# A four-layer decoder trunk on eight cores: row transposes by DMA in five of nine blocks, weight loads spread over a layer, and the last block in another order

## The chip, the cores and the metric

The program runs on the eight cores of one Trainium2 chip. Each core takes one prompt sequence of 2048 rows and 16 of the 128 sample sequences (8 rows each, 128 rows together), and holds all weights one after the other. No data passes between cores. The metric is the device time in microseconds of the slowest core.

## What is computed

Four layers, even and odd in turn, each with an RMS norm ahead and one behind:

```python
def even_layer(x, hist_a, hist_b, start_pos, pre_g, post_g, w_in, w_out, conv_w, pool_w, pool_scale):
    h = rms_norm(x, pre_g)
    z = jnp.einsum("btd,de->bte", h, w_in)              # 1024 -> 6 x 512
    zb, zc, zh, ga, p, gb = jnp.split(z, 6, axis=-1)
    ya, new_a = short_conv_mixer(zb, zc, zh, ga, hist_a, conv_w)        # 3 taps, times silu(ga)
    yb, new_b = multiscale_pool_mixer(p, gb, hist_b, pool_w, pool_scale, start_pos)
    o = jnp.einsum("bte,ed->btd", jnp.concatenate([ya, yb], axis=-1), w_out)
    return x + rms_norm(o, post_g), new_a, new_b

def odd_layer(x, hist_d, pre_g, post_g, w_in, w_out, ln_g, ln_b, w_s, b_s, dw_w, dw_b, cln_g, cln_b):
    h = rms_norm(x, pre_g)
    z = jnp.einsum("btd,de->bte", h, w_in)
    u, v, gc, za, zb, gd = jnp.split(z, 6, axis=-1)
    yc, vn = chunk_sgu_mixer(u, v, gc, ln_g, ln_b, w_s, b_s)            # u * (tril(W) LN(v) + b) * silu(gc)
    yd, new_d = conformer_conv_mixer(za, zb, gd, hist_d, dw_w, dw_b, cln_g, cln_b)
    #  silu(LN(conv31(za * sigmoid(zb)) + dw_b)) * silu(gd)
    o = jnp.einsum("bte,ed->btd", jnp.concatenate([yc, yd], axis=-1), w_out)
    return x + rms_norm(o, post_g), new_d, vn
```

## The kernel before

A layer is nine blocks: 0 to 3 are prompt rows in 256s, 4 is the sample rows (128), 5 to 8 the rest of the prompt. The 36 blocks (`steps`, number `si`) run one after the other; `st.nx` and `st.prev` are the blocks behind and ahead. Even layers are the layers 0 and 2, odd ones 1 and 3; "even" and "odd" block stand for a block of such a layer.

Every engine has its own program, written out by hand for all blocks in order, and the engines wait on counting semaphores: `S.h.up(key)` raises one, `S.h.at(key)` names the value at which that piece is done. So an engine's order is exactly the order of the code, and a wait holds all that is written behind it.

A block's rows pass three stages. ScalarE squares the rows in XT (`pre_square`), GpSimd takes the power (`pre`), DVE writes the normed rows as bf16 into HB (`h_rows`), and TensorE transposes them, eight 128 x 128 pieces for a tile of 128 rows, into HT (`h_turn`), from where ScalarE copies them to H (`h_evac`). This is done for the next block while the present one is multiplied. Then come six projections of 512 columns from H (`inproj`; `v_rows` for v), into three PSUM buffers of U that go round in the order of `PESEQ`. Their results pass through ScalarE and DVE to YB. The output projection of a block (`outproj`, 32 matmuls in two tiles O0 and O1) is written inside the next block; then ScalarE squares it (`post_square`), GpSimd takes the power (`post`), and DVE scales it and adds it to XT (`post_rows`), which SyncE stores and loads again three blocks later.

In an odd block the convolution needs its rows from XEB shifted by one to three places in four partition groups of BIG, four DMAs inside SBUF (`shifted`, L1146). Its result gets its bias on ScalarE (L663), is cast on DVE (L905), and TensorE takes the mean over the channels (`ln_mean`, L406). DVE takes the mean off (`ln_center`), ScalarE squares (`ln_square`), TensorE sums (`ln_var`), ScalarE copies (`ln_dev`), GpSimd takes the power (`ln_pow`, L1026 and L1029), TensorE spreads it over the partitions (`ln_bcast`, L427), DVE scales (`ln_scale`, L723), ScalarE takes the silu (`ln_silu`, L550) and DVE multiplies with the gate (`y_d`, L732). The part behind `ln_var` lies in the next block.

The weights pass through RING, 12 slots of one chunk (1024 x 512, read as f32 and written as bf16 by a DMA of GpSimd); a layer has eight chunks, six for the input and two for the output projection, and a slot is free when the last block of the layer has used it. `load_chunk(n)` waits for that and issues.

## Time and profile before

| | us |
|---|---|
| median of three runs (lowest, highest) | 1272.09 (1210.25, 1381.07) |
| the profiled execution, its time | 1221.6 |
| its span on the slowest core, number 6 | 1220.6 |
| spans of the eight cores | 1199.9 to 1220.6 |
| TensorE busy | 1111.8 |
| DVE, ScalarE, GpSimd busy | 707.1, 475.7, 175.0 |
| mean granted TensorE clock, share of full | 0.965 on core 6 |

The profile is of one execution. Busy times of engines overlap. A number in brackets behind a row of the time line is the idle time of the engine just before it, with what ended it. The granted clock has two levels, 2.4 GHz (1.0) and 1.2 GHz (0.5).

### The profile page before, as it was taken

To read this page: it belongs to the slowest core of one execution; us is meant where nothing else is said; L and a number is where in the kernel's file an instruction comes from. 1 tells how busy PE (TensorE), PEld (TensorE's weight loads), DVE (VectorE), ACT (ScalarE), POOL (GpSimd) and SP (SyncE) were. 2 spreads that over 40 slices of the span, in tenths; PEclk is the share of its full clock that TensorE was granted. 3 is DMA by queue.
4 is the path that set the end of the run, shared out by engine and by line. 5 is a ranking of instruction groups with operands and counts; after the bars stand their busy time and mean duration, and the time that the engine had idled before them with its cause. 6 is when DMAs were issued, how large, how long until landed. Compare 5 with 4: busy or idle time off the path is not lost.

```text
span 1220.6 us, 28053 instructions; the slowest of 8 cores (1199.9 to 1220.6 us)
## 1 busy us (share of the span) xinstructions
PE 1111.8 (91%) x10996; PEld 857.8 (70%) x11032; DVE 707.1 (58%) x1041; ACT 475.7 (39%) x761; POOL 175.0 (14%) x334
## 2 busy tenths in 40 slices
PE   3599989999899987999889999999989998799994
PEld 2477777777667765777667777777767776577772
DVE  3377876765445453555466677677635555455544
ACT  2233343343334442445443434333334434245432
POOL 2022110112111110111211213011211111011110
PEclk9799999999899997999999999999989999899997
DMA  9968841228992555234799233212693444724221
GB/s 162 177 148 145 181 141 35 70 89 129 212 222 71 123 141 147 77 109 122 126 178 169 75 96 119 91 64 86 100 208 85 107 133 110 179 75 109 75 70 41
DMA packets 71298, 146.41 MB, mean 120 GB/s; under 512 B 7264, under 2 KB 40928, under 8 KB 71136
## 3 DMA queue, kind: packets, MB, share of 16 engines
q1 hardware_dynamic: 37600, 110.80, 31.5%
q0 software_dynamic: 33568, 33.82, 21.1%
q8 instruction: 89, 1.46, 0.5%
q14 instruction: 41, 0.34, 0.1%
HBM read 115.57 MB, written 40.50 MB: 128 GB/s over the span
## 4 chain that ended last, share of the span: by engine, by line
PE 72%; DMA 11%; DVE 5%; ACT 4%; issue 4%; POOL 2%; SPq 1%; ACTq 0%; DVEq 0%; POOLq 0%
PE U L311 46%; PE U L341 13%; PE U L396 5%; DMA BIG<-XEB 5%; DMA RING<-w_in 3%; PE U L321 3%; PE HT L355 2%; SPq L1146 1%; DMA y_p<-XT 1%; DVE U L704 1%; ACT HB L504 1%; DMA XT<-y_p 1%; ACT BIG L550 1%; DMA XT<-xp 1%; DVE XT L707 1%
## 5 line engine op out<-in xcount | busy, mean ns | idle before, releaser
L311 PE MATMUL U<-H,RING 128*128 128x256 bf16 (+1 forms) x6336 | 689.9, 270 | 17.1 <-DMA RING<-w_in 8.0
L311 PEld LDWEIGHTS U<-H,RING 128*128 128x128 bf16 x6336 | 594.5, 99 | 90.2 <-issue 20.5
L341 PE MATMUL U<-RING,YB 128*128 128x512 bf16 x1070 | 241.7, 384 | 10.8 <-DVE YB L732 10.0
L341 PEld LDWEIGHTS U<-RING,YB 128*128 128x128 bf16 x1088 | 107.3, 99 | 139.6 <-issue 18.8
L704 DVE SCALAR_TENSOR_TENSOR U<-U,SM,GPOST 128x1024 f32<-128x1024 f32 x68 | 87.8, 1291 | 59.7 <-POOL SM L1009 59.2
L492 ACT ACTIVATE H<-HT 128x1024 bf16<-128x1024 bf16 x68 | 69.7, 1026 | 90.4 <-PE HT L355 90.4
L694 DVE SCALAR_TENSOR_TENSOR HB<-XT,SM,GPRE 128x1024 bf16<-128x1024 f32 x68 | 84.5, 1282 | 28.3 <-POOL SM L998 28.3
L521 ACT ACTIVATE T<-U 128x1024 bf16<-128x1024 f32 x68 | 69.5, 1021 | 70.5 <-PE U L341 67.6
L995 POOL TENSOR_SCALAR SM<-SM 128x2 f32<-128x2 f32 (+1 forms) x36 | 8.8, 243 | 609.5 <-ACT HB L504 609.5
L396 PE MATMUL U<-BIG,WP 128*32 128x256 bf16 (+1 forms) x2304 | 70.9, 287 | 23.4 <-DMA BIG<-XEB 21.0
L707 DVE TENSOR_TENSOR XT<-XT,U 128x1024 f32<-128x1024 f32 x68 | 83.1, 1222 | 7.1
L396 PEld LDWEIGHTS U<-BIG,WP 128*32 128x32 bf16 x2304 | 63.0, 105 | 32.1 <-issue 29.2
L504 ACT ACTIVATE HB<-XT 128x1024 bf16<-128x1024 f32 x68 | 71.0, 1045 | 27.4 <-DMA XT<-y_p 16.7
L355 PE MATMUL HT<-IDB,HB 128*128 128x128 bf16 x544 | 43.4, 224 | 37.1 <-DVE HB L694 30.8
L826 DVE SCALAR_TENSOR_TENSOR T<-BIG,PAR,T 128x256 f32<-128x256 f32 (+1 forms) x144 | 56.5, 465 | 28.9 <-ACT T L580 28.9
L355 PEld LDWEIGHTS HT<-IDB,HB 128*128 128x128 bf16 x544 | 35.2, 100 | 49.0 <-issue 45.6
L321 PE MATMUL U<-RING,H 128*128 128x512 bf16 x254 | 59.6, 387 | 7.9 <-DVE T L880 7.1
L874 DVE SCALAR_TENSOR_TENSOR XEB<-T,U 128x1024 bf16<-128x1024 f32 (+1 forms) x18 | 21.0, 1165 | 67.2 <-ACT T L621 67.2
L580 ACT ACTIVATE T<-BIG,PAR 128x256 f32<-128x256 f32 (+1 forms) x72 | 29.9, 485 | 74.6 <-DVE BIG L812 74.6
L621 ACT ACTIVATE T<-U 128x1024 f32<-128x1024 f32 (+1 forms) x18 | 17.5, 973 | 101.5 <-PE U L311 97.4
L321 PEld LDWEIGHTS U<-RING,H 128*128 128x128 bf16 x272 | 26.9, 99 | 36.0 <-issue 8.7
L663 ACT ACTIVATE BIG<-U,PAR 128x256 f32<-128x256 f32 (+1 forms) x72 | 27.3, 462 | 59.9 <-PE U L396 59.9
(88 smaller groups left out, 864.4 us busy)
## 6 DMA issues: line engine op xcount, KB each, us to landing
y_p<-XT SPq DMA_DIRECT2D x64, 512.0 KB, 3.6
RING<-w_in POOLq DMA_DIRECT2D x24, 1024.0 KB, 26.5
XT<-y_p SPq DMA_DIRECT2D x48, 512.0 KB, 5.0
BIG<-XEB SPq DMA_DIRECT2D x64, 287.0 KB, 5.2
XT<-xp SPq DMA_DIRECT2D x16, 512.0 KB, 5.4
RING<-w_out POOLq DMA_DIRECT2D x8, 1024.0 KB, 40.0
BIG<-XEB SPq DMA_DIRECT2D x8, 608.0 KB, 10.8
GPRE<-norm_pre SPq DMA_DIRECT2D x4, 512.0 KB, 7.4
```

Source lines behind the costliest of these rows:

```text
L311: ins = pe.matmul(u4(st, name)[:, g, :], lhsT=RING[:, slot(st, c), k, g * 128:(g + 1) * 128], rhs=H[:, st.si % 2, k, 0:st.n], start=(k == ...
L321: ins = pe.matmul(un(st, "v")[:, ti * 512:(ti + 1) * 512], lhsT=H[:, st.si % 2, k, ti * 128:(ti + 1) * 128], rhs=RING[:, slot(st, 3), k, : ...
L341: ins = pe.matmul(un(st, name)[:, hf * 512:(hf + 1) * 512], lhsT=YB[:, k, ti * 128:(ti + 1) * 128], rhs=RING[:, slot(st, 6 + hf), k, :], s ...
L355: ins = pe.transpose(out=HT[:, k, :], in_=HB[:, ti, k * 128:(k + 1) * 128], identity=IDB[:, :])
L396: ins = pe.matmul(u4(st, "conv")[32 * j:32 * j + 32, J, :], lhsT=WP4[:, m_, q, :], rhs=rhs, start=(m_ == 0), stop=(m_ == 7), tile_position ...
L492: return a.activation(out=out, in_=in_, func=AF.Copy)
L504: a.activation(out=HB[:, ti, :], in_=XT[:, q % NX, :], func=AF.Square, scale=1.0 / 32.0, accum_out=MSP[:, ti:ti + 1]).then_inc(*S.msp.up(( ...
L521: a.activation(out=YSQ[:, :], in_=un(st, "out%d" % ti), func=AF.Square, scale=1.0 / 32.0, accum_out=MSO[:, ti:ti + 1]).then_inc(*S.mso.up( ...
L694: v.scalar_tensor_tensor(out=HB[:, ti, :], in0=XT[:, q % NX, :], scalar=RSP[:, ti:ti + 1], in1=GPRE[:, :], op0=ALU.mult, op1=ALU.mult).the ...
L704: v.scalar_tensor_tensor(out=o, in0=o, scalar=RSO[:, ti:ti + 1], in1=GPOST[:, :], op0=ALU.mult, op1=ALU.mult).then_inc(*S.og.up((st.si, ti)))
L707: v.tensor_tensor(out=x, in0=x, in1=o, op=ALU.add).then_inc(*S.xn.up((st.si, ti)))
L826: v.scalar_tensor_tensor(out=Y3[:, g], in0=SX[:, g, :, k:k + T], scalar=CAW[:, i, k, g:g + 1], in1=Y3[:, g], op0=ALU.mult, op1=ALU.add).th ...
```

## The change

Four things are changed.

The rows of the blocks 2, 3, 6, 7 and 8 of each layer (`dma_turn`) are transposed from HB to H by DMAs that ScalarE issues (`h_dma`), two a block, behind `post_square` of the block ahead; `h_turn` and `h_evac` leave these blocks out. The others keep TensorE's transposes.

The chunks of weights: four are issued in the last block of a layer as before, and the other four one each in the blocks 2, 5, 6 and 7.

The last block of the last layer has its own order: u and the convolution are done ahead of the previous block's output projection, whose second tile has `ln_bcast` between its halves (`halfway`); the scale, the silu and the product with the gate are done in two halves of 128 rows, and the product is written to the free half of H (`y_in`).

In an even block, `ln_scale` of the block ahead stands before the pooling sums and not behind them. That is one block, the first of layer 2.

```diff
-         "odd": ("za", "zb", "gc", "v", "O0", "O1", "conv", "u", "gd", "mix"),
+         "odd last": ("za", "zb", "gc", "v", "u", "conv", "gd", "mix", "O0", "O1"),
...
+        self.dma_turn = b in (2, 3, 6, 7, 8)
...
         def h_turn(st, ti):
-            if st is None or ti >= st.nt:
+            if st is None or ti >= st.nt or st.dma_turn:
                 return
...
+            if st.nx is None:
+                inproj(st, 4)
+                conv(st)
+                inproj(st, 5)
+                ln_mean(st)
+                spatial(st)
+                outproj(st.prev, 0)
+                ln_var(st)
+                outproj(st.prev, 1, halfway=st)
...
-        ln_bcast(steps[-1])
         outproj(steps[-1], 0)
         outproj(steps[-1], 1)
...
+        def h_dma(st):
+            if st is None or not st.dma_turn:
+                return
+            two = steps[st.si - 2]
+            a.wait_ge(*S.pp.at((two.si, "gb" if two.par == 0 else "gd")))
+            for ti in range(st.nt):
+                a.wait_ge(*S.h.at((st.si, ti)))
+                a.dma_start_transpose(out=H[:, st.si % 2, :, ti * 128:(ti + 1) * 128], in_=HB[:, ti, :]).then_inc(
+                    *S.hev.up((st.si, ti), 16))
...
             post_square(st.prev, 0)
             post_square(st.prev, 1)
+            h_dma(st.nx)
             h_evac(st.nx, 0)
             h_evac(st.nx, 1)
...
+                bias_d(st)
                 gd_silu(st)
-            a.wait_ge(*S.pp.at((st.si, "conv")))
...
+                ln_square(st)
+                ln_dev(st)
+                post_square(st.prev, 0)
+                for ti in range(2):
+                    ln_silu_half(st, ti)
+                post_square(st.prev, 1)
...
+            ln_scale(st.prev)
             v.wait_ge(*S.px.at(st.si))
...
-            ln_scale(st.prev)
             y_d(st.prev)
...
+            if st.nx is None:
+                for ti in range(2):
+                    ln_scale_half(st, ti)
+                for ti in range(2):
+                    y_d_half(st, ti)
+                    post_rows(st.prev, ti)
...
             if st.ends:
                 for c in range(4):
-                    load_chunk(n0 + c)
+                    load_chunk(st.chunk0 + NSLOT + c)
             if st.par == 1:
                 v_scale(st)
             post(st.prev, 0)
+            if st.nx is None:
+                ln_pow(st)
             post(st.prev, 1)
-            if st.si in (1, 2):
-                load_chunk(6 + 2 * st.si)
-                load_chunk(7 + 2 * st.si)
-            if st.begins and st.l:
-                load_chunk(n0 + 6)
-                load_chunk(n0 + 7)
-            if st.ends:
-                load_chunk(n0 + 4)
-            if st.par == 1 and st.kind == "p":
+            if st.b in (2, 5, 6, 7):
+                load_chunk(st.chunk0 + 8 + (2, 5, 6, 7).index(st.b))
+            if st.par == 1 and st.kind == "p" and st.nx is not None:
                 ln_pow(st)
-            if st.ends:
-                load_chunk(n0 + 5)
```

How the instructions stand. TensorE in the last block, before. L311 is an input projection, L321 v, L341 the output projection (x32: both tiles of a block), L396 the convolution, L406, L416 and L427 mean, variance and broadcast of the layer norm, L468 the spatial mix.

```order
L321 MATMUL U<-RING,H 128x512 x16
L341 MATMUL U<-RING,YB 128x512 x32
L396 MATMUL U<-BIG,WP4 32x256 x128
L311 MATMUL U<-H,RING 128x256 x32
L406 MATMUL ML<-T6,MEANB 128x256 x4
L311 MATMUL U<-H,RING 128x256 x32
L416 MATMUL ML<-MEANB,T6 128x1 x8
L468 MATMUL U<-WMT,DVN 128x128 x8
L427 MATMUL ML<-IDENT,SM 128x128 x2
L341 MATMUL U<-RING,YB 128x512 x32
```

The same in the change, where the lines have other numbers: L327 v, L317 input projection, L408 convolution, L418, L428 and L439 the layer norm, L452 the mix, L350 output projection.

```order
L327 MATMUL U<-RING,H 128x512 x16
L317 MATMUL U<-H,RING 128x256 x32
L408 MATMUL U<-BIG,WP4 32x256 x128
L317 MATMUL U<-H,RING 128x256 x32
L418 MATMUL ML<-T6,MEANB 128x256 x4
L452 MATMUL U<-WMT,DVN 128x128 x8
L350 MATMUL U<-RING,YB 128x512 x16
L428 MATMUL ML<-MEANB,T6 128x1 x8
L350 MATMUL U<-RING,YB 128x512 x8
L439 MATMUL ML<-IDENT,SM 128x128 x2
L350 MATMUL U<-RING,YB 128x512 x8
L350 MATMUL U<-RING,H 128x512 x32
```

The previous block's output projection moved from ahead of the convolution to behind the mix, around the variance and the broadcast.

ScalarE in an odd block, before: values of v (L647), squares of the output rows (L521), bias of the convolution (L663), the copies from HT to H (L492), and the square of the layer norm (L536).

```order
L647 ACTIVATE DVN<-U,SM 128x512 x2
L521 ACTIVATE T6,SM<-U 128x1024 x2
L663 ACTIVATE BIG<-U,PAR 128x256 x4
L492 ACTIVATE H<-HT 128x8x128 x2
L536 ACTIVATE T6<-BIG 128x1024
```

The same place in the change (L709, L550, L561 the transposing DMAs, L581 the bias, L588).

```order
L709 ACTIVATE DVN<-U,SM 128x512 x2
L550 ACTIVATE T6,SM<-U 128x1024 x2
L561 DMA_TRANSPOSE H<-HB 128x8x128 x2
L581 ACTIVATE BIG<-U,PAR 128x256 x4
L588 ACTIVATE T6<-BIG 128x1024
```

The two copies behind the bias are gone, and two issues stand ahead of it.

## Rows read from the trace of the kernel before

**Rows 1.** The page: engine share, DMA queue, the chain by engine.
```profile
PE 1111.8 (91%) x10996; PEld 857.8 (70%) x11032; DVE 707.1 (58%) x1041; ACT 475.7 (39%) x761; POOL 175.0 (14%) x334
...
q0 software_dynamic: 33568, 33.82, 21.1%
...
PE 72%; DMA 11%; DVE 5%; ACT 4%; issue 4%; POOL 2%; SPq 1%; ACTq 0%; DVEq 0%; POOLq 0%
```

**Rows 2.** Time line of an even block: start us, us, engine, line.
```profile
249.41 2.48 DVE L694 SCALAR_TENSOR_TENSOR HB<-XT,SM,GPRE 128x1024 bf16<-128x1024 f32 x2 [0.27 <-POOL SM L998]
...
252.75 0.61 PE L355 MATMUL HT<-IDB,HB 128*128 128x128 bf16 x8
...
253.20 3.66 PE L311 MATMUL U<-H,RING 128*128 128x256 bf16 x32
254.10 0.19 ACT L521 ACTIVATION_READ_ACCUMULATOR T<-U 128x1 f32 x1
...
260.63 0.60 PE L379 MATMUL U<-DVN,PW 128*128 128x256 bf16 x4
```

**Rows 3.** Time line of an odd block.
```profile
1148.69 3.70 PE L396 MATMUL U<-BIG,WP 128*32 128x256 bf16 x128
...
1150.00 0.20 ACT L521 ACTIVATION_READ_ACCUMULATOR T<-U 128x1 f32 x1
...
1150.75 0.55 POOL L1009 TENSOR_TENSOR SM<-SM 128x1 f32<-128x1 f32 x1
...
1152.56 1.57 ACT L663 ACTIVATE BIG<-U,PAR 128x256 f32<-128x256 f32 x4 [2.37 <-PE U L396]
...
1154.28 0.69 DVE L905 CAST T<-BIG 128x1024 bf16<-128x1024 f32 x1
```

**Rows 4.** The copies of XEB (L1146): length of issue in ns, landing in us.
```profile
L1146 SPq DMA_DIRECT2D BIG<-XEB x72: 548/629/4524, 300.1 to 1174.4; - x72
...
DMA to landing us min/median/max: 4.0/5.3/13.1
```

**Rows 5.** Time line of TensorE (one row DVE) at the changes of layer.
```profile
315.30 5.35 PE L396 MATMUL U<-BIG,WP 128*32 128x256 bf16 x128 [4.03 <-DMA BIG<-XEB]
...
322.80 0.33 PE L355 MATMUL HT<-IDB,HB 128*128 128x128 bf16 x3 [1.76 <-issue]
323.04 5.32 PE L311 MATMUL U<-H,RING 128*128 128x256 bf16 x32
...
355.93 3.70 PE L396 MATMUL U<-BIG,WP 128*32 128x256 bf16 x127 [1.27 <-DMA BIG<-XEB]
...
605.87 5.12 PE L311 MATMUL U<-H,RING 128*128 128x256 bf16 x30 [1.76 <-issue]
...
632.10 1.23 DVE L732 TENSOR_TENSOR YB<-BIG 128x1024 bf16<-128x1024 f32 x1 [2.41 <-ACT BIG L550]
...
633.79 8.54 PE L341 MATMUL U<-RING,YB 128*128 128x512 bf16 x31 [3.37 <-DVE YB L732]
...
674.52 0.61 PE L355 MATMUL HT<-IDB,HB 128*128 128x128 bf16 x8 [2.99 <-DVE HB L694]
674.96 5.21 PE L311 MATMUL U<-H,RING 128*128 128x256 bf16 x31
...
905.14 6.29 PE L396 MATMUL U<-BIG,WP 128*32 128x256 bf16 x128 [4.23 <-DMA BIG<-XEB]
```

**Rows 6.** Time line of the last block.
```profile
1171.60 4.69 SPq L1146 DMA_DIRECT2D BIG<-XEB  x4
...
1175.68 7.07 PE L341 MATMUL U<-RING,YB 128*128 128x512 bf16 x32
...
1195.70 0.69 POOL L1029 TENSOR_TENSOR SM<-SM 128x2 f32<-128x2 f32 x1
...
1196.65 0.68 PE L427 MATMUL ML<-IDENT,SM 128*128 128x128 f32 x4 [2.10 <-POOL SM L1029]
...
1203.25 8.95 PE L341 MATMUL U<-RING,YB 128*128 128x512 bf16 x31 [5.92 <-DVE YB L732]
```

155 lines of the change are left out of this document (102 added, 53 removed).

## The prediction

> **What bounds the kernel.** I read the page first [rows 1]: TensorE is busy 91% of the span and the chain that ended last runs on it for 72%. So time is won in two ways only: fewer TensorE instructions while it is full, and fewer holes where it stands. Then I read one full block of each kind on the time line. In an even block [rows 2] TensorE has no hole: the two groups of eight transposes (L355) stand between the output projection and the input projections, each moving the next matmul by 0.45 us (252.75 to 253.20). In an odd block [rows 3] it is the same. Last I read the holes: at the changes of layer [rows 5] and in the last block [rows 6]. The reader should see in rows 5 that the releaser in brackets is a DMA, a DVE operation or "issue", and that several rows behind a hole are longer than the same 32 matmuls elsewhere (5.32 us against 3.66): they ran at the lower clock level.
>
> **Part 1, transposes.** Twenty blocks (2, 3, 6, 7, 8 of four layers), two row tiles each, lose 40 groups of eight TensorE transposes: 40 x 0.45 = 18.0 us off the full engine. ScalarE loses 40 copies and gains 40 issues of a DMA that the trace of before has nowhere. Both the time until H lands and the time for which an issue holds ScalarE have to be bounded.
>
> Landing, even block. The DMAs are issued behind both squares of the output rows, from 254.3 (254.10 + 0.19 [rows 2]); HB is ready by then (249.41 + 2.48 = 251.89). The output projection ends at 252.75, then come two input projections (3.49 each: 260.63 - 252.75, less the 0.9, by two) and the mix (0.4), so the next block wants H at 252.75 + 7.4 = 260.2. That leaves 5.9 us for the pair. The nearest rows are the copies of XEB inside SBUF, 287 KB each where the tile has 256 KB: 0.63 us between issues, landing 4.0 at the least, 5.3 in the middle, 13.1 at the worst [rows 4]. The second lands 4.6, 5.9 or 13.7 us after the first issue: no wait, none, or 7.8 us. I take the middle, as the tile is nearest to that copy in size, plus 0.5 us, since the XT stores and loads start beside it: 10 even blocks x 0.5 = 5 us. Where the wait is above some 2 us the lower clock comes on top: behind the hole of 2.99 us, 31 matmuls took 5.21 instead of 3.5 [rows 5], 1.7 us more.
>
> Landing, odd block. Behind the output projection stand conv, two input projections and the small ones: 3.63 + 3.49 + 0.4 + 3.49 + 0.2 + 0.5 = 11.7 us, of which 1.5 pass before the first issue (1150.00 + 0.20 against 1148.69 [rows 3]). Allowance 10.2 us: 0 to 3.5 us wait, I take 0.
>
> Issue, odd block. The next thing on ScalarE behind the two issues is the bias of the convolution (L663), then DVE's cast (L905), then the mean on TensorE. The cast ends at 1154.97; without the transposes the mean would be wanted at 1148.69 + 3.63 + 3.49 = 1155.8. The bias may therefore start 0.8 us later than its 1152.56, at 1153.4, and the issues begin at 1150.2: each may hold ScalarE 1.6 us before TensorE waits. SyncE's rows for one issue are 0.55 to 4.5, median 0.63 [rows 4]: 0 to 5.8 us a block. I take 0, nearest to the median. In an even block the next on ScalarE is the gate (L596), wanted 3.5 us into the next block; with 8 us for both issues: nothing.
>
> Sum of part 1: -18 + 5 = **-13 us** (bounds -18 to about +150: ten even blocks of 7.8 + 1.7 and ten odd ones of 5.8 + 1.7, less 18).
>
> The page "VectorE: DVE Perf Modes" of the Trainium skill, section "The three transpose paths", speaks against this change: it puts a 128x128 bf16 transpose at 1309 ns by DMA and 390 ns by TensorE. The trace has the second as eight in 0.45 us. Taken one after the other, 16 such DMA blocks a pair would be an estimate of 21 us, 15 too late in each even block and 11 in each odd one, some 240 us in all. "Advanced Engine Details and Errata", section "X-Bar Transpose (TRN2)", says the reverse, that they are as fast as regular DMAs; by that the copies of XEB are the right rows. No row here decides.
>
> **Part 2, weight chunks.** Before, eight chunks are issued at each change of layer (fewer at the last), now four there and four in the blocks 2, 5, 6, 7. A chunk takes 21.1% x 1220.6 / 32 = 8.05 us of all 16 DMA engines [rows 1], so eight are 64 us and four 32. From layer 2 to 3 there are only four before, too, and the price of that is in row 905.14: 4.23 us of hole plus 6.29 - 3.70 = 2.6 of slow clock, 6.8 us. From layer 0 to 1 it is 4.03 + 1.76 + 1.7 (conv 5.35) + 1.7 (5.32 against 3.66) + 1.27 = 10.5 [rows 5]. So I take -3.7 us there. From layer 1 to 2, the hole of 2.99 us and its 1.7 of slow clock hang on XT being loaded behind chunks that are gone: -4.7. The hole of 1.76 at 605.87 remains, since the same four chunks are issued in the block before. The scale of the layer norm (L723) is moved there ahead of the pooling sums on DVE. Row 633.79 stands 3.37 us for the product (L732), which stood 2.41 us for ScalarE's silu; with the scale ahead, the silu runs beside the pooling sums and the 2.41 go. What is late next is the same product, by the 1.0 us that is left, too short for the clock: 2.4 + 1.6 (8.54 against 6.9) = -4.0. Together **-12.4 us** (bounds 0 to -19: nothing comes, or every hole named closes).
>
> The four moved chunks are issued by GpSimd behind post of the second tile. What is queued behind an issue (0.93 us) is the variance of the layer norm, which comes 8 us later in an odd block, and the taps: free. Their 8 us of DMA time begin some 2 us behind the transposes of the same block and end before the next XEB copies. The cover is that distance; gone, a chunk beside the pair brings it towards the 13.1.
>
> **Part 3, last block.** Before, TensorE works 26 us from the start of the previous output projection (1175.68) and stands 2.10 and 5.92 us; then the last projection takes 8.95 instead of 6.9 (7.07 with its 32nd matmul) [rows 6]. In the change the previous projection (6.9 us) lies in these holes. What is late next: the convolution comes 3.4 us earlier (1179.3), but the last XEB copy, issued at about 1174.4, lands at 1179.7: 0.4 us. The broadcast waits for GpSimd's power, which now stands behind post of the first tile: end of projection to end of that post is 2.6 us (1148.69 to 1151.30 [rows 3]), plus 1.0 for the power (0.69 and the operation ahead of it), 3.6, less the 0.2 and 1.75 of the work between: 1.8 us. From the broadcast to the first half of the product took 5.92 us for whole tiles, half that for halves, less 1.75 of the second half-projection: 1.2 us. Holes left 3.4 us, none over 2, so no slow clock: 8.0 + 2.1 - 3.4 = **-6.7 us** (bounds -2 to -9). The second half-product stands behind post_rows on DVE (1.29 + 1.22), 3.2 us in all, under the 3.4 of the first projection.
>
> **Sum.** 1221.6 - 13 - 12.4 - 6.7 = **1189 us**, against the profiled execution's own 1221.6 (span 1220.6). That one lies between the lowest of the three runs, 1210.25, and their median, 1272.09; the runs scatter by more than any term.
>
> **Rivals.**
> A. As forecast, transposes mostly hidden: 1189, from 1173 (all hidden, on a run like the lowest: 1210 - 37) to 1197. Chance 0.45. For it: 5.9 us against 5.93 in even blocks, room in odd ones.
> B. They cost what they save: 1.0 us in each even block, 0.8 in each odd one: part 1 is 0, 1202 us. Issues near 2 us, landings near 7 after the first. Chance 0.23.
> C. Slower than before: an issue holds ScalarE 3 us. The mean then waits 6.0 - 3.2 = 2.8 us in ten odd blocks, the pair lands 6.0 + 4.0 = 10 us after the first issue and the next even block waits 4.1, and each of the 20 holes costs 1.7 of slow clock: 28 + 41 + 34 - 18 = +85, 1287 us. It decides from (18 + 19) / 20 = 1.9 us a block of DMA transposes: up to there parts 2 and 3 pay for it. The issue of a form that no row shows speaks for it; the short SyncE issues against. Chance 0.16.
> D. The transposes go block by block and slowly, at the worst landing of the XEB copies: 10 x (7.8 + 1.7) + 10 x (3.5 + 1.7) - 18 = +129, 1332 us. Chance 0.06. The 1309 ns of the page named above would lead here and farther.
> E. Parts 2 and 3 don't come, since the four chunks left keep the DMA engines full over the same critical copies: none to half of their 19 us, 1199 to 1209. Chance 0.10. For it: row 905.14.
>
> **Numbers.** Likeliest 1189. Range 1170 to 1260: it holds A, B and E and the lower part of C; A's own is 1173 to 1197. Two per cent, about what a measurement of this kernel can tell from no change, is 24 us, so faster needs less than 1197: nearly all of A and a little of E and B, 0.48. Slower, C and D: 0.21. Between, 0.31.
>
> **What would show it.** In the profile after: L355's count down by 320; H written by DMA, with a landing under 6 us for the second of a pair; no idle time of TensorE before the first input projection of blocks 3, 7, 8 and before the mean of the layer norm in odd ones. At the layer changes 0 to 1 and 1 to 2, holes like those of 2 to 3. The last output projection some 6.5 us sooner behind the last value projection. The prediction is wrong if a transposing DMA holds ScalarE over 1.6 us or lands over 8 us after the first issue.

## Result, and the profile after

The changed kernel takes 1202.6 us (median of 20 runs, 1197.1 to 1399.6), the kernel before 1212.5 us (median of 20 runs beside them); the ratio is 0.9936, 95% interval 0.9918 to 0.9954. It is 0.6% faster, clear of its error, where 2.7% were forecast, and stays under the 2% that the prediction asked for to call a kernel faster. In some executions of either kernel the cores of one die or of both run at a lower granted clock and take longer (the highest times here); ratios and intervals leave these out. The profiled execution of the changed kernel has a time of 1197.1 us, its lowest, and a span of 1196.0. The one of before had 1221.6, 9 us above the median of its 20 runs. So the two spans differ by 24.6 us and the medians by 9.9, and a term is read below from its block, never from the spans; the sizes of whole changes are read from the ratios.

The page of the changed kernel, slowest core: busy times; queues of DMA; groups of instructions (busy, mean ns, idle before them with what ended most of it); issues of DMA with the median time until they landed.

```profile
span 1196.0 us, 27380 instructions; the slowest of 8 cores (1181.1 to 1196.0 us)
PE 1085.6 (91%) x10675; PEld 834.5 (70%) x10712; DVE 706.7 (59%) x1043; ACT 438.2 (37%) x725; POOL 175.1 (15%) x334
q0 software_dynamic: 33568, 33.82, 21.1%
q10 hardware_dynamic: 42240, 10.49, 6.0%
L317 PE MATMUL U<-H,RING 128*128 128x256 bf16 (+1 forms) x6336 | 687.1, 270 | 39.4 <-DMA H<-HB 21.4
L367 PE MATMUL HT<-IDB,HB 128*128 128x128 bf16 x224 | 19.2, 235 | 36.3 <-DVE HB L759 31.7
RING<-w_in POOLq DMA_DIRECT2D x24, 1024.0 KB, 17.4
```

TensorE has 320 transposes fewer (224 where there were 544), as the diff says. The queue of the transposing DMAs, q10, is new: 6.0% of 1196 us for 20 pairs is 3.6 us of all 16 DMA engines a pair. And the input projections now wait 21.4 us for H: more than the 18 us that the transposes gave back.

The transposing DMAs by their own line, core 6:

```profile
L561 ACTq DMA_TRANSPOSE H<-HB x40: 1247/1297/2936, 87.3 to 1132.5; - x40
  PE U L317: 21.4, 10
DMA to landing us min/median/max: 3.1/4.8/15.1
```

An issue holds ScalarE 1.25 to 1.3 us, under the 1.6 that the odd blocks allow, and one lands after 4.8 us in the middle, 15.1 at the worst. Six of the ten waits on the time line of core 6 (the others are 1.18 us at 123.89, 1.02 at 233.00, 0.84 at 670.79 and 0.53 at 699.78):

```profile
203.52 14.13 PE L317 MATMUL U<-H,RING 128*128 128x256 bf16 x128 [1.68 <-DMA H<-HB]
...
262.15 14.13 PE L317 MATMUL U<-H,RING 128*128 128x256 bf16 x128 [0.69 <-DMA H<-HB]
538.21 5.14 PE L317 MATMUL U<-H,RING 128*128 128x256 bf16 x32 [6.67 <-DMA H<-HB]
574.60 3.65 PE L317 MATMUL U<-H,RING 128*128 128x256 bf16 x32 [1.65 <-DMA H<-HB]
...
779.12 15.80 PE L317 MATMUL U<-H,RING 128*128 128x256 bf16 x128 [3.12 <-DMA H<-HB]
813.33 15.80 PE L317 MATMUL U<-H,RING 128*128 128x256 bf16 x128 [4.07 <-DMA H<-HB]
```

Eight waits stand in even blocks, 13.1 us together, two in odd ones (8.3 us). Behind the three longest the matmuls are slower than the same form elsewhere (15.80 against 14.13, 5.14 against 3.66 for 32): 1.5 to 1.7 us more for each. On this core the part on the transposes is -18 + 21.4 + 4.8 = +8 us. All ten stand in layers 0 to 2; layer 3, which loads no chunks, has none.

The even block that answers to [rows 2], where the DMAs are issued:

```profile
254.31 1.02 ACT L550 ACTIVATE T<-U 128x1024 bf16<-128x1024 f32 x1 [2.34 <-PE U L350]
254.46 1.25 ACTq L561 DMA_TRANSPOSE H<-HB  x1
255.79 1.31 ACTq L561 DMA_TRANSPOSE H<-HB  x1
256.47 0.94 POOL L1082 DMA_DIRECT2D RING<-w_in  x1
256.56 3.09 SPq L1190 DMA_DIRECT2D y_p<-XT  x2
260.87 0.60 PE L391 MATMUL U<-DVN,PW 128*128 128x256 bf16 x4
```

The reader should see three things. The first issue starts while ScalarE's last square still runs (254.46 within 254.31 + 1.02), a us sooner than forecast. The second issue, the chunk and the stores of y_p begin within 0.8 us of one another: there is no distance between the pair and its neighbours. And H, wanted at 261.47, is there at 262.15. The packets in the trace tell which neighbour disturbed the pair here: those of the stores (q1) begin 3.8 us after the first issue, those of the chunk (q0) only 5.5 us after it, and the pair's last packet ends at 5.7 us. It was the stores.

The worst place, layer 1 block 6, the same core:

```profile
520.09 2.57 ACTq L561 DMA_TRANSPOSE H<-HB  x1
522.12 0.94 POOL L1082 DMA_DIRECT2D RING<-w_in  x1
522.74 1.29 ACTq L561 DMA_TRANSPOSE H<-HB  x1
523.05 2.87 SPq L1190 DMA_DIRECT2D y_p<-XT  x2
...
530.93 0.61 PE L452 MATMUL U<-WMT,DVN 128*128 128x128 bf16 x8
```

Here the chunk is issued ahead of the second transposing DMA. TensorE stands from 531.5 to 538.2, the 6.67 us above. On the eight cores this pair keeps its queue busy for 8 to 21 us, and the block takes 41.1 us in the mean (33.1 on the one core whose pair took 8, up to 44.9), where it took 34.0 before; the next one takes 35.3. Again the packets tell why: on seven cores at least 1056 of the pair's 2112 packets, which is a whole tile of 128 rows, had not ended when the chunk's first packet moved, 3.9 to 5.4 us after the first issue; on the eighth core it was 63. In what follows a block's time runs from its first input projection to that of the next and is the mean over the eight cores.

The change of layer 0 to 1, which answers to [rows 5]:

```profile
261.82 7.95 SPq L1182 DMA_DIRECT2D XT<-y_p  x2
269.86 0.39 SPq L1195 DMA_DIRECT2D GPRE<-norm_pre  x1
285.54 2.48 DVE L759 SCALAR_TENSOR_TENSOR HB<-XT,SM,GPRE 128x1024 bf16<-128x1024 f32 x2 [6.12 <-DMA GPRE<-norm_pre]
287.08 1.01 PE L367 MATMUL HT<-IDB,HB 128*128 128x128 bf16 x8 [3.88 <-DVE HB L759]
287.89 5.72 PE L317 MATMUL U<-H,RING 128*128 128x256 bf16 x32
319.52 3.71 PE L408 MATMUL U<-BIG,WP 128*32 128x256 bf16 x128 [0.70 <-DMA BIG<-XEB]
```

The hole of 4.03 us ahead of the convolution has shrunk to 0.70. A new one of 3.88 us with slow matmuls behind it (5.72) stands 32 us earlier. The second load of XT on SyncE waits for a store that lands 10.1 us after its issue (its row covers 7.95 us), beside the chunk of block 7, issued at 256.47 and landed at 278.0. GPRE is issued behind that load, at 269.86, lands 15.6 us later (6.3 in the kernel before), and DVE waits 6.12 us for it; the four chunks of block 8 are issued only from 282.60 on. At the change 1 to 2 the 3.37 us ahead of the output projection are 0.27, and the hole of 2.99 is gone; a hole of 1.21 us stands ahead of a group of transposes (633.17) where there was none.

The last block, against [rows 6]:

```profile
1159.98 3.70 PE L408 MATMUL U<-BIG,WP 128*32 128x256 bf16 x128 [0.57 <-DMA BIG<-XEB]
1175.86 0.92 PE L439 MATMUL ML<-IDENT,SM 128*128 128x128 f32 x4 [2.31 <-POOL SM L1125]
1176.57 3.38 PE L350 MATMUL U<-RING,YB 128*128 128x512 bf16 x8
...
1180.56 7.07 PE L350 MATMUL U<-RING,H 128*128 128x512 bf16 x31 [0.62 <-DVE H L817]
```

Holes of 0.57, 2.31 and 0.62 us where 0.4, 1.8 and 1.2 were expected, and behind the 2.31 the lower clock: eight matmuls in 3.38 us, where fifteen had taken 3.40 eight us earlier. This slow clock cost almost nothing: the last projection waits for DVE's product anyhow. In the version with the last block and the scale alone (first of the experiments below) core 6 has the same hole of 2.31 us, runs the same eight matmuls in 1.89 us, and then stands 2.07 us for the product. From the broadcast to the last projection it is 4.5 us there and 4.7 here. The view by windows gives the granted clock (the last number but two) of the stretch ahead of the broadcast, of these eight, and of the 6.67 us and its 32 matmuls in layer 1 block 6:

```profile
1168.20:1173.50 5.30, 5.28 (x31) 2.35 (x30) 3.78 (x6) 2.60 (x5) 0.00 (x0) 1.00 0.00 0
1176.60:1179.95 3.35, 3.35 (x9) 1.02 (x7) 1.62 (x3) 2.22 (x6) 0.00 (x0) 0.56 0.00 0
531.00:538.20 7.20, 0.54 (x11) 0.39 (x9) 2.88 (x5) 1.09 (x2) 0.90 (x2) 0.74 1.18 229
538.20:543.30 5.10, 5.09 (x34) 3.97 (x35) 0.00 (x0) 0.00 (x0) 0.00 (x0) 0.70 0.32 129
```

Full clock ahead of the hole, 0.56 of it behind, which is near the lower of the two levels, 1.2 GHz; after the longer hole 0.70 in the mean of 5.1 us.

### The profile page after: what moved, and what is told of

Its sections match the earlier page's. It is cut to its first block, busy times and chain, and to the rows that moved or that the text cites. A ratio compares the mean times of both kernels' runs of the same rounds, so it can differ in the third digit from the quotient of the medians.

```text
span 1196.0 us, 27380 instructions; the slowest of 8 cores (1181.1 to 1196.0 us)
## 1 busy us (share of the span) xinstructions
PE 1085.6 (91%) x10675; PEld 834.5 (70%) x10712; DVE 706.7 (59%) x1043; ACT 438.2 (37%) x725; POOL 175.1 (15%) x334
## 3 DMA queue, kind: packets, MB, share of 16 engines
q10 hardware_dynamic: 42240, 10.49, 6.0%
## 4 chain that ended last, share of the span: by engine, by line
PE 66%; DMA 17%; DVE 5%; issue 4%; ACT 3%; POOL 2%; SPq 2%; ACTq 1%; DVEq 0%; POOLq 0%
PE U L317 42%; PE U L350 13%; DMA H<-HB 6%; PE U L408 4%; DMA BIG<-XEB 4%; PE U L327 3%; DMA RING<-w_in 3%; SPq L1233 1%; DMA GPRE<-norm_pre 1%; DVE U L769 1%; DMA y_p<-XT 1%; ACTq L561 1%; DMA XT<-xp 1%; DVE XT L772 1%; PE HT L367 1%
## 5 line engine op out<-in xcount | busy, mean ns | idle before, releaser
L317 PE MATMUL U<-H,RING 128*128 128x256 bf16 (+1 forms) x6336 | 687.1, 270 | 39.4 <-DMA H<-HB 21.4
L317 PEld LDWEIGHTS U<-H,RING 128*128 128x128 bf16 x6336 | 594.2, 99 | 119.2 <-issue 47.2
L350 PE MATMUL U<-RING,YB 128*128 128x512 bf16 x1038 | 231.5, 381 | 2.2 <-DVE YB L801 0.7
L350 PEld LDWEIGHTS U<-RING,YB 128*128 128x128 bf16 x1056 | 103.1, 98 | 124.1 <-issue 5.4
L759 DVE SCALAR_TENSOR_TENSOR HB<-XT,SM,GPRE 128x1024 bf16<-128x1024 f32 x68 | 84.5, 1281 | 28.9 <-POOL SM L1094 15.1
L550 ACT ACTIVATE T<-U 128x1024 bf16<-128x1024 f32 x68 | 69.4, 1021 | 61.8 <-PE U L350 56.0
L408 PE MATMUL U<-BIG,WP 128*32 128x256 bf16 (+1 forms) x2304 | 66.1, 276 | 15.6 <-DMA BIG<-XEB 14.6
L408 PEld LDWEIGHTS U<-BIG,WP 128*32 128x32 bf16 x2304 | 59.8, 101 | 24.1 <-issue 22.6
L327 PE MATMUL U<-RING,H 128*128 128x512 bf16 x254 | 57.8, 379 | 3.5 <-DVE T L968 2.6
L641 ACT ACTIVATE T<-BIG,PAR 128x256 f32<-128x256 f32 (+1 forms) x72 | 29.9, 485 | 77.1 <-DVE BIG L900 77.1
L683 ACT ACTIVATE T<-U 128x1024 f32<-128x1024 f32 (+1 forms) x18 | 17.5, 974 | 110.7 <-PE U L317 107.5
L367 PE MATMUL HT<-IDB,HB 128*128 128x128 bf16 x224 | 19.2, 235 | 36.3 <-DVE HB L759 31.7
L658 ACT ACTIVATE T<-U 128x1024 f32<-128x1024 f32 (+1 forms) x18 | 17.6, 976 | 83.8 <-PE U L317 83.8
L327 PEld LDWEIGHTS U<-RING,H 128*128 128x128 bf16 x272 | 26.5, 98 | 30.7 <-issue 2.5
L581 ACT ACTIVATE BIG<-U,PAR 128x256 f32<-128x256 f32 (+1 forms) x72 | 27.3, 462 | 55.9 <-PE U L408 55.9
L709 ACT ACTIVATE DVN<-U,SM 128x512 bf16<-128x512 f32 x32 | 23.1, 774 | 65.0 <-DVE SM L985 59.3
## 6 DMA issues: line engine op xcount, KB each, us to landing
RING<-w_out POOLq DMA_DIRECT2D x8, 1024.0 KB, 38.3
```

The lines of the kernel that those rows point to most:

```text
L317: ins = pe.matmul(u4(st, name)[:, g, :], lhsT=RING[:, slot(st, c), k, g * 128:(g + 1) * 128], rhs=H[:, st.si % 2, k, 0:st.n], start=(k == ...
L327: ins = pe.matmul(un(st, "v")[:, ti * 512:(ti + 1) * 512], lhsT=H[:, st.si % 2, k, ti * 128:(ti + 1) * 128], rhs=RING[:, slot(st, 3), k, : ...
L350: ins = pe.matmul(un(st, name)[:, hf * 512:(hf + 1) * 512], lhsT=y_in(st)[:, k, ti * 128:(ti + 1) * 128], rhs=RING[:, slot(st, 6 + hf), k, ...
L367: ins = pe.transpose(out=HT[:, k, :], in_=HB[:, ti, k * 128:(k + 1) * 128], identity=IDB[:, :])
L408: ins = pe.matmul(u4(st, "conv")[32 * j:32 * j + 32, J, :], lhsT=WP4[:, m_, q, :], rhs=rhs, start=(m_ == 0), stop=(m_ == 7), tile_position ...
L550: a.activation(out=YSQ[:, :], in_=un(st, "out%d" % ti), func=AF.Square, scale=1.0 / 32.0, accum_out=MSO[:, ti:ti + 1]).then_inc(*S.mso.up( ...
```

## Experiments

Each was timed against the kernel before on the same chip, in four groups on two chips; the diffs are against the changed kernel. Ratios of different groups are compared with care: the changed kernel itself, timed again in a later group, gave 0.9937 after 0.9936.

| kernel | ratio to before, 95% interval | mean span |
|---|---|---|
| last block and scale alone | 0.9943 [0.9923, 0.9963] | 1200.3 |
| last block, scale and the spread chunks | 0.9928 [0.9904, 0.9952] | 1202.7 |
| last block, scale and the transposes | 0.9821 [0.9794, 0.9849] | 1177.1 |
| changed kernel | 0.9936 [0.9918, 0.9954] | 1191.0 |
| changed kernel again | 0.9937 [0.9914, 0.9960] | 1195.1 |
| pair between the squares | 0.9783 [0.9755, 0.9812] | 1177.5 |
| chunk later in its block | 0.9790 [0.9761, 0.9820] | 1190.0 |
| both | 0.9782 [0.9751, 0.9812] | 1181.8 |
| pair early, chunks as before | 0.9773 [0.9740, 0.9805] | 1189.9 |
| pair early, GPRE early | 0.9770 [0.9742, 0.9798] | 1182.2 |
| chunks in blocks 3, 4 | 0.9953 [0.9927, 0.9979] | 1200.3 |
| pair early, chunks in 3, 4 | 0.9927 [0.9899, 0.9955] | 1202.9 |
| pair early, chunks in 2, 3, 5, 6 | 0.9764 [0.9740, 0.9789] | 1179.4 |
| chunks in 1, 2, 5, 7 | 0.9828 [0.9782, 0.9874] | 1187.1 |
| pair early, chunks in 1, 2, 5, 6 | 0.9693 [0.9656, 0.9730] | 1175.1 |

The mean span is over the eight cores of one profiled execution; it scatters by some 10 us against the ratio, as the rows of 1190.0 and 1189.9 show, and decides nothing.

**The parts apart.** First the last block and the moved scale alone.

```diff
-        self.dma_turn = b in (2, 3, 6, 7, 8)
+        self.dma_turn = False
...
-            if st.b in (2, 5, 6, 7):
-                load_chunk(st.chunk0 + 8 + (2, 5, 6, 7).index(st.b))
+            if st.si in (1, 2):
+                load_chunk(6 + 2 * st.si)
+                load_chunk(7 + 2 * st.si)
+            if st.begins and st.l:
+                load_chunk(n0 + 6)
+                load_chunk(n0 + 7)
+            if st.ends:
+                load_chunk(n0 + 4)
...
+            if st.ends:
+                load_chunk(n0 + 5)
```

> The change with every block's rows transposed by TensorE and the weight chunks issued as before: only the new order of the last block and the earlier layer-norm scale at the start of layer 2 are left. Theory 1 (each part pays about what its own block shows in the trace after, and the transposes are spoilt by the chunks beside them): block 35 shorter by 4.7 us, block 18 by 3 us, nothing else, so about 7 to 8 us less than before, ratio 0.994. Rival (the gain of the last block is lost to the spread between the cores): under 3 us.

The same with the chunks spread (only the first of the two edits):

> The change without DMA transposes (TensorE for all blocks): chunks spread over the layer and the new last block. Theory 1: layers 0 to 1 and 1 to 2 gain some 8 us over before in blocks 9, 10 and 17 to 19, block 8 still pays for the later load of the pre-norm gains, the last block gives 4.7: 12 to 15 us less than before, ratio 0.989. Rival (the spread chunks disturb the odd blocks by themselves, whatever transposes there): block 15 over 36 us here too.

And with the transposes by DMA, the chunks as before (only the second):

> The change with the weight chunks issued as before (eight at a change of layer); the DMA transposes and the new last block stay. Theory 1 (a pair of transposes is hidden unless a chunk moves beside it): the blocks of layer 1 with the numbers 6 and 7 take 33.1 us instead of 40.2 and 35.3, even blocks wait under 0.5 us each, the second of a pair lands under 6 us after its issue; the changes of layer cost what they did before. Sum: 7.7 of the last block and layer 2's start, 17 of the transposes: about 25 us less than before, ratio 0.98. Rival (the DMA transposes are slow by themselves or collide with the row stores): layer 1 block 6 still over 38 us, even blocks still wait 0.7 to 1.7 us, ratio 0.990 or above.

Measured against before: -0.57%, -0.72% and -1.79%. So the last block and the scale bring 6.9 us of 1213; the spread adds 1.8 to that, inside the error; the transposes add 14.8. Added up this is 23.5 us, and the changed kernel, which has all three, has 7.8. Some 16 us go only where transposes and spread meet. The blocks say where the most of it goes: with the transposes and no spread layer 1 block 6 takes 33.2 us, with the spread and no transposes 34.0, with both 41.1, and the block behind it 33.1, 34.0 and 35.3. That is 10 us; some 5 more are in the blocks 5 to 7 of the even layers. Against it stands layer 1 block 1, where the bunch of loads of before lies on a pair: 41.1 us without the spread, 33.1 with it.

Two expectations missed. The spread alone was to bring 12 to 15 us in all and brought 8.7 (0.9928): layer 1 block 1 fell by 3.1 us against the version without it, but layer 3 block 0 rose by 2.5. And with the transposes alone the even blocks were to wait under 0.5 us: TensorE still waits 1.0 us for H ahead of layer 0 block 7 (mean of the cores), with no chunk near, and the pairs of blocks 6 and 7 of layer 0 keep their queue 5.8 to 6.0 and 4.5 to 4.8 us, as in the changed kernel on most cores. So the rival, a collision with the row stores, is right for these blocks, and the chunk for layer 1 block 6.

**The pair issued sooner.**

The same move is made in even and in odd blocks.

```diff
             post_square(st.prev, 0)
+            h_dma(st.nx)
             post_square(st.prev, 1)
-            h_dma(st.nx)
```

> The change with one move: on ScalarE the two transposing DMAs are issued between the squares of the two output tiles, not behind both. They start some 2.5 us sooner and so end before the chunk of the same block begins to move. Theory 1 (the order of pair and chunk decides): no block waits for H, layer 1 block 6 takes 33.1 us, even blocks 28.3; 20 us less than before or more, about 10 us less than the change, ratio to before 0.982. Rival (the issue holds ScalarE up and the second square and its rows are late next): even blocks as before the move, odd ones longer by about 1 us.

Measured 0.9783, 1.6% less than the changed kernel. An even block, time line of core 6 (28 us, to be set beside the one above):

```profile
249.94 2.65 ACTq L561 DMA_TRANSPOSE H<-HB  x2
...
252.85 1.02 ACT L550 ACTIVATE T<-U 128x1024 bf16<-128x1024 f32 x1 [2.87 <-PE U L350]
255.02 0.94 POOL L1082 DMA_DIRECT2D RING<-w_in  x1
258.88 0.60 PE L391 MATMUL U<-DVN,PW 128*128 128x256 bf16 x4
259.32 2.89 PE L317 MATMUL U<-H,RING 128*128 128x256 bf16 x25
```

The pair now starts 5.1 us ahead of the chunk, not 2.0, and ahead of the stores too; no idle time stands ahead of row 259.32, and the second square is not held up. In this kernel the pairs of even blocks keep their queue 2.8 to 2.9 us, where it was mostly 4.5 to 6 beside the stores (in block 5 of either even layer four cores take 5.6 to 7.8 us still, and block 6 of layer 2 3.2 to 3.9). Layer 1 block 6 takes 33.3 us; its block 5 has one pair of 15.1 us, on core 2, and this one too had 1116 packets left when the chunk's first moved. So this edit takes away two losses, and the next one tells them apart.

**The chunk issued later instead.**

```diff
-            if st.b in (2, 5, 6, 7):
-                load_chunk(st.chunk0 + 8 + (2, 5, 6, 7).index(st.b))
             if st.par == 1 and st.kind == "p" and st.nx is not None:
                 ln_pow(st)
+            if st.b in (2, 5, 6, 7):
+                if st.par == 0:
+                    p.wait_ge(*S.gb.at(st.si))
+                load_chunk(st.chunk0 + 8 + (2, 5, 6, 7).index(st.b))
```

> The changed kernel with the chunk of the blocks 2, 5, 6 and 7 issued later in its block: behind the power of the odd block's second norm, and in an even block behind GpSimd's wait for the gate gb. The two transposing DMAs stay where the change has them. Theory (the pair is slow because the chunk's DMA lies on it): the pair of layer 1 block 6 lands in 3 to 5 us and not in 15, this block takes 33.1 to 33.6 us (41.1 before the move), the even blocks with a chunk lose at most 0.6 us, and the mean span falls from 1191.0 to 1178 to 1183 us; ratio to the kernel before 0.975 to 0.984. Rival (it is the issue behind the second square that is too late, whatever else moves): layer 1 block 6 stays at 38 us or more, mean span 1187 to 1192, ratio 0.990 to 0.996.

Ratio 0.9790: the theory's, with the pairs where the change has them. Layer 1 block 6 takes 33.1 us, the block behind it 33.1. The pairs of blocks 6 and 7 of layer 0 still keep their queue 5.7 to 6.0 and 4.5 to 4.9 us, with the chunk gone from them. Summed over the run and averaged over the cores, TensorE's waits for H are 14.4 us in the changed kernel, 2.5 with the chunks as before, 2.9 with the pair early and 2.3 here. The forecast of the mean span missed (1190.0, not 1178 to 1183): the first blocks of layers 1 and 3 now take 42.9 and 43.8 us (37.6 and 38.5 in the changed kernel). That the chunk of block 7, issued still closer to the change of layer, makes them long is likely and was not tried apart.

**Both cures.**

> Both cures at once: the pair issued between the two squares and the chunk issued later. If both remove the same loss (the chunk's DMA on the pair), there is nothing left for the second: within 0.3% of the kernel with the pair between the squares alone, whose ratio was 0.978, so 0.975 to 0.981. If they remove two losses, they add: ratio 0.968 to 0.972.

0.9782: the same loss, removed once. What the stores cost the pairs of even blocks, gone here and still there with the chunk later alone, is inside the error of the ratios. TensorE's waits for H are gone on all cores, and the first blocks of layers 1 and 3 are long here too (42.7 and 41.1 us).

**One chunk alone.**

```diff
-            if st.b in (2, 5, 6, 7):
-                load_chunk(st.chunk0 + 8 + (2, 5, 6, 7).index(st.b))
+            if st.b in (1, 2, 5, 7):
+                load_chunk(st.chunk0 + 8 + (1, 2, 5, 7).index(st.b))
```

> The changed kernel with one of its four chunks moved: the one of block 6 now in block 1, the others in 2, 5 and 7, the pairs where the change has them. Theory (it is the chunk between the two issues of layer 1 block 6 that costs, and nothing else of the spread costs as much): layer 1 block 6 takes 33.1 us and not 38 to 41, the block behind it 33.1 and not 35 to 37, together 7 to 10 us less; all other blocks stay within 1 us but layer 1 block 1, which may take 33.1 to 35; ratio to the kernel before 0.985 to 0.988. Rival (the loss is made by the chunks of blocks 5, 6 and 7 following each other, not by the one beside the pair): the loss moves to layer 1 block 5 or 7, ratio 0.991 to 0.996.

Ratio 0.9828, 1.1% or 13 us under the changed kernel: one chunk of four is moved out of block 6, and layer 1 block 6 takes 33.2 us and the one behind it 33.5 (41.1 and 35.3), 9.8 us less. Block 5 stays at 32.1, so the loss did not move. The forecast was missed in two points: the ratio is under its 0.985 to 0.988, though its interval reaches into them, and three blocks grew by more than 1 us (layer 0 block 8 by 2.1, layer 1 block 0 by 1.5, layer 3 block 0 by 1.1). The moved chunk stands beside a pair again, that of block 1, and costs nothing there in layer 1 (33.1 us). Core 4, at the place of the 6.67 us:

```profile
525.60 1.25 ACTq L561 DMA_TRANSPOSE H<-HB  x1
526.93 1.66 ACTq L561 DMA_TRANSPOSE H<-HB  x1
528.28 2.88 SPq L1190 DMA_DIRECT2D y_p<-XT  x2
...
536.78 3.66 PE L317 MATMUL U<-H,RING 128*128 128x256 bf16 x32
540.72 4.53 PE L317 MATMUL U<-H,RING 128*128 128x256 bf16 x40
```

The projections follow one another, with the small operations between them and no hole.

**Is the spread worth anything, once the pair is out of its way?** The early pair with the loads of before:

> The pair issued between the two squares, the loads of chunks as in the kernel before, the new last block. What the spread of the chunks is worth once the pair is out of its way: by the blocks of the earlier runs the spread takes 2.7 us at layer 0 block 8, about 0.7 at layer 2 block 8 and 2.5 at the block behind it, and gives some 5 us around the layer change 0 to 1. Theory: nothing to measure between the two, ratio 0.976 to 0.984. Rival (the chunks in a bunch lie on a pair, 12 to 17 us for one pair in the kernel without the spread): the block behind the layer change takes 36 us or more and the ratio is over 0.984.

0.9773 against 0.9783: nothing to measure, in the theory's range, though the rival's sign is there as well: the pair behind the change of layer keeps its queue 12 to 19 us and its block takes 41.8 us.

**GPRE sooner.**

```diff
                 q.dma_start(out=x_rows(st, ti, True), in_=XT[:, k % NX, :]).then_inc(*XOUT[k % NX].up(k, 16))
+            if st.b == 6 and st.l < 3:
+                q.wait_ge(*S.h.at((st.si + 2, 1)))
+                gains(GPRE, norm_pre, st.l + 1, S.gpre)
             for ti in range(st.nt):
                 x_load(st.q0 + ti + NX)
```

(Its place in the loop over the blocks is taken out.)

> The pair issued between the two squares, the chunks spread, and the gain rows GPRE of the next layer issued on SyncE in block 7 between the two stores and the loads of XT behind them, where the changed kernel has them behind these loads. Theory (the spread delays GPRE, and DVE waits for it): DVE's wait for GPRE falls from 13.8 us in three places to under 3, layer 0 block 8 goes from 31.9 to 29.2 to 29.8 us and layer 2 block 8 from 29.9 to 29.2, the mean span falls by 3 to 5 us from 1177.5, ratio 0.973 to 0.977. Rival (the stores ahead of it are what is late, and GPRE stands behind them still): 0 to 1 us, ratio 0.977 to 0.981; or the loads of XT now come late and the block behind gets longer by 1 us or more.

0.9770, the rival. DVE's waits for GPRE at the changes of layer, on three cores and of 0.4 to 8.7 us without this edit, are gone; those that are left, 5.0 to 7.5 us on five cores, stand at the start of the program, as in the kernel before. But layer 0 block 8 takes 34.3 us against 31.9, since the loads of XT now stand behind GPRE: ScalarE waits for them up to 6.4 us on core 6 and 7.7 on core 7. What is late at this change of layer is SyncE's queue, whatever stands last in it.

**Chunks out of all blocks that issue a pair.** Two in block 3, two in block 4.

```diff
-            if st.b in (2, 5, 6, 7):
-                load_chunk(st.chunk0 + 8 + (2, 5, 6, 7).index(st.b))
+            if st.b in (3, 4):
+                load_chunk(st.chunk0 + 2 + 2 * st.b)
+                load_chunk(st.chunk0 + 3 + 2 * st.b)
```

> The changed kernel with the places of the transposing pairs as they are and the four spread chunks moved to blocks that issue no pair: two in block 3 and two in block 4 of each layer. Theory (a chunk slows the pair issued in the same block, and a chunk in block 7 slows the loads and GPRE at the change of layer): layer 1 block 6 takes 33.1 us and not 41.1, the block behind it 33.1 and not 35.3, layer 0 block 8 takes 29.2 and not 30.6, layer 2 block 8 29.2; the even blocks with a pair keep their waits of 0.5 to 1.7 us; mean span 1175 to 1180 us; 1.2 to 1.6% faster than the changed kernel on the same chip. Rival (two chunks at once in a block delay the loads of XT and of the sample state, blocks 3 to 5 longer by 2 us or more each): under 0.5% faster than the changed kernel.

The blocks named by the theory came as it said (layer 1 block 6 33.1 us, layer 0 block 8 29.2, layer 2 block 8 29.2), and the rival decides the total all the same: layer 1 blocks 4 and 5 take 48.5 and 43.5 us where they took 36.0 and 32.1. The sample block, core 6:

```profile
432.77 0.62 SPq L1247 DMA_DIRECT2D BIG<-st_d  x1
446.94 1.81 ACT L673 ACTIVATE XEB<-BIG 128x1920 bf16<-128x1920 f32 x1 [16.88 <-DMA BIG<-st_d]
449.40 0.69 DVE L962 SCALAR_TENSOR_TENSOR XEB<-T,U 128x512 bf16<-128x512 f32 x1 [15.57 <-ACT T L683]
451.21 3.19 PE L327 MATMUL U<-RING,H 128*128 128x512 bf16 x7 [15.37 <-DVE T L968]
```

A load of 960 KB, wanted at once, stands beside two chunks and lands 14 us after its issue; ScalarE, DVE and TensorE wait 15 to 17 us one for the other. The same chunks with the early pair:

> Both: the pair between the two squares, the four chunks two in block 3 and two in block 4. If a chunk in a block of a pair no longer costs anything once the pair is issued early, this gives what the version with the blocks 2, 3, 5 and 6 gives, within 0.3%; if it still costs (pairs of 3.5 to 5 us in the odd blocks), it gives 1 to 3 us more, since the pairs then take 2.8 to 2.9 us everywhere but at the change of layer. Mean span 1168 to 1175 us.

0.9927, the same loss (49.1 and 44.3 us); neither expected figure came. One chunk in block 3 and none in block 7:

> The pair issued between the two squares, and one chunk each in the blocks 2, 3, 5 and 6, none in block 7. Theory (the chunk of block 7 is what makes the change of layer 0 to 1 long): layer 0 block 8 takes 29.2 us (31.9 with the chunk in block 7), layer 2 block 8 29.2, the blocks behind no longer than 38; mean span 1170 to 1175 us, 0.2 to 0.6% less than the version with block 7. Rival (four chunks at the change cost this whatever stands ahead of them): block 8 and the block behind it take together what they took, 69 to 70 us, and nothing is measured.

0.9764; layer 0 block 8 takes 29.2 us and layer 2 block 8 29.2 (31.9 and 29.9), so the chunk of block 7 is what makes them long. It is paid for in the sample block, 43.4 us for 35.8, and the mean span and the gain over the version with block 7 (0.2%, inside the error) stay short of the theory or at its edge.

**The changed kernel again.**

> The changed kernel once more, unaltered, so that it stands beside the next three on one chip. Ratio to the kernel before 0.992 to 0.996 as in its first timing, if the chip makes no difference; the runs so far were made on more than one chip, and if the layer changes go otherwise on another chip it may be up to 1% away from this.

0.9937. Layer 1 block 6 takes 38.2 us, the block behind 36.8, layer 0 block 8 34.0: the same places.

**Chunks where nothing stands.**

The pair between the two squares, and

```diff
-            if st.b in (2, 5, 6, 7):
-                load_chunk(st.chunk0 + 8 + (2, 5, 6, 7).index(st.b))
+            if st.b in (1, 2, 5, 6):
+                load_chunk(st.chunk0 + 8 + (1, 2, 5, 6).index(st.b))
```

> The pair issued between the two squares, the chunks in the blocks 1, 2, 5 and 6: none in block 7, where the change of layer pays, and none in block 3, where the load of the sample state (960 KB) pays. Theory: layer 0 block 8 takes 29.2 us, layer 1 block 4 35 to 37 us (43.4 with a chunk in block 3), mean span 1168 to 1174 us, ratio to the kernel before 0.970 to 0.974, the best of all versions. Rival (a chunk in block 1, just behind the change of layer, lengthens it or the pair of block 1 as the bunch did): layer 1 block 1 takes 35 us or more, ratio 0.975 to 0.980.

Ratio 0.9693, 1180.6 us against 1217.7: the fastest of all, 2.4% under the changed kernel. Layer 0 block 8 takes 29.2 us, layer 1 block 1 33.3, block 4 37.2, block 6 33.1; the rival did not come. The spread is worth 0.8% here (0.9693 against 0.9773 with the loads of before, in another group; the intervals don't touch), some 10 us. That this is near the 8.4 of the forecast is luck: it is won where the bunch of loads lay on a pair (layer 1 block 1 33.3 us for 41.8, layer 2 block 1 28.3 for 33.0), and no such pair was in the forecast's sum.

## Why the prediction was wrong

The direction was right and the size was not: 7.8 us (0.64% of 1212.5) instead of 32. By the parts timed alone: the last block and the scale gave 6.9 us (10.7 forecast), the spread 1.8 (8.4), the transposes 14.8 (13), and spread and transposes together took back 15.7, which the sum had at nothing.

**The cover between pair and chunk: the step that failed.** The prediction said that the chunk's DMA begins "some 2 us behind the transposes of the same block", that "the cover is that distance", and that without it a chunk brings the pair towards the 13.1; then it took no cost. Its own figure for the pair was 5.9 us from the first issue to the second landing, so a distance of 2 us could not cover it. Measured from issue to issue the chunk comes 2.0 us behind the first of the pair and 0.7 behind the second, or between the two, while a pair needs 4.5 us to land with nothing beside it. The price named for the case, up to 13.1 us, was reached and passed (15.1). Three experiments show it from three sides: pair sooner (0.9783), chunk later (0.9790), this one chunk away (0.9828), all from 0.9936. It makes the odd allowance of 10.2 us fail too, in two blocks of the ten (6.67 and 1.65 us on core 6). The prediction's own sign of being wrong, a landing over 8 us after the first issue, is there.

**Landing, +5: mis-sized.** On core 6 the second DMA of an even block's pair lands 4.6 to 10.6 us after the first issue, 7.6 in the median, where 5.9 were taken, and the eight waits are 13.1 us. The half microsecond for the XT stores beside the pair was too little: in the version without the spread, with no chunk near, the pairs of layer 0 blocks 6 and 7 still land after 7.8 and 6.6 us. Alone, without the spread, the transposes gave 14.8 us for 13 forecast; part of that is luck, as the next point brought a gain that was not in the sum.

**Transposes, -18.** Right: 40 groups gone. Unforeseen was a gain: in the blocks 5 of layers 0 and 2 TensorE stood 1.49 us for HB ahead of its transposes (at 194.36 of the trace of before). With the wait on a DMA and not in TensorE's row these blocks take 24.8 us instead of 27.4 where no chunk disturbs them.

**Issue on ScalarE, 0.** Right where nothing disturbs: 1.25 to 1.3 us a piece, under the allowance of 1.6. An odd block without disturbance takes 33.09 us and not 33.99, the full 0.9. At some places an issue holds ScalarE longer (2.57 us at 520.09, 2.94 at the most on this core).

By the Trainium skill, "VectorE: DVE Perf Modes", section "The three transpose paths", one 128x128 block takes 1309 ns by DMA, which would give 21 us for 16 blocks in a row (an estimate). Here a pair of 16 such blocks keeps its queue 2.8 us alone, so the blocks don't go one after the other at that price. By the Trainium skill, "Advanced Engine Details and Errata", section "X-Bar Transpose (TRN2)", transposing DMAs are as fast as regular ones; the trace agrees: one of 256 KB lands 3.1 us after its issue at the least, a copy of XEB of 287 KB after 4.0. The 16 to 21 us of the disturbed pairs are near the 21 by chance only, since taking one chunk away removes them.

**Chunks, -8.4 without the scale: mis-sized.** 1.8 us measured without the transposes. The holes behind the change 0 to 1 did shrink (layer 1 block 1 takes 34.0 us there, 37.1 without the spread and 38.3 in the kernel before). But "the four chunks left there" did not stand alone; with block 7's there were five, and at the change 2 to 3, which had only four before, layer 3 block 0 rose from 36.2 to 38.7 us. In the kernels that have the transposes too, the stores, XT and GPRE also come late ahead of the change, up to 8.9 us on a core (38.1 for 29.2) in layer 0 block 8; without them this block takes 29.4.

**Scale, -4.0.** Measured 3.3: the first block of layer 2 takes 31.2 us and not 34.6.

**Last block, -6.7: mis-sized.** Measured 4.7 (59.4 to 54.8), and 3.4 with the last block and the scale alone (56.0). The step that failed is the path from the broadcast to the first half of the product, "half that for halves": 5.92 us for whole tiles fell to 3.8, not to 3.0. With the hole ahead of the broadcast, 2.31 us for 1.8, the holes at full clock are 0.57 + 2.31 + 2.07 = 5.0 us (the last from the version with the last block and the scale alone), where 3.4 were taken. That eight slow matmuls fill a part of the last one in the changed kernel makes 0.2 us. The two versions differ by the last projection: 7.07 us at full clock on all cores of the changed kernel, some 8.75 on seven cores of the other, where its first matmuls ran slow. The sentence "none over 2, so no slow clock" did not hold: the hole expected at 1.8 us was 2.31, and the rows of before had slow matmuls behind 1.76 us already (5.12 us for 30, at 605.87).

**Base.** The sum started from the profiled execution, 1221.6, 9 us above the median since measured. That shifts the absolute number, not the change.

**Rivals.** The 1202 us of B are the 1202.6 measured by luck: B stands some 19 us under a base that was 9 too high, and 7.8 were measured. Its cause, landings near 7 us in even blocks, was there in part. C and D did not come. E named a part of it, that chunks keep the DMA engines full over critical copies.

**Open.** In block 2 of layer 1, with pair and chunk in the same order, the pair took 4.0 to 5.8 us: its second DMA was issued 1.3 us after the first on all cores, and 42 to 63 packets were left when the chunk's first moved. In block 6 that issue came 2.4 to 3.9 us after the first on six cores, and on a seventh it held ScalarE 4.3 us. So the pair is lost where a whole tile is still to move when the chunk begins. Why the second issue is late in block 6, also in the version without the spread (2.0 to 2.7 us on five cores), is not shown.

## What to carry over

A DMA's cover is a span of time that has to be larger than the DMA's own time with its neighbours on the queues: list what is issued within its landing, on every queue, from the time line, and look in the packets at what has moved when the neighbour begins. When bulk loads are spread, look at what each one meets in its new block: here a pair of transposes (10 us), a change of layer (up to 9 on a core) or a load of sample state (24); with the pair early, the same four loads in other blocks made 2.4% (0.9927 against 0.9693). And two changes that are each good can cost each other's gain: time them apart and together.
